# Paired down columns: the order of block rests, of the last tile's leftovers and of the additions onto x

## The diff under test

DVE makes the block rests of the first down pair ahead of the leftovers. `gate_second(b)`, the two `update`s and `f_lo(b)` go into the first pair, behind `c22`, `ug1`, `x1` and `x22`; `f_hi_of_pair(b)` on ACT goes behind the first `p1(behind(n))`. `c22` of a down pair writes its sum over the copy U3B in place of GS, so that it need not wait for `x11`; `x22` reads U3B, and the next `u3` waits for `x22`. `x11` and `x12` (264 columns each) become one `x1` of 528 columns at the pair's end.

```diff
@@ pair_steps
-        sums.append(("ug2", b))
+        if j == 2:
+            sums.append(("ug2", b))
         for n in paired(j):
             if n == paired(j)[0]:
                 gates.append(("p1", n))
             gates += [("u2", n), ("u3", n), ("p1", behind(n))]
-            sums += [("c11", n), ("x11", n), ("c22", n), ("ug1", n), ("x22", n), ("c12", n), ("x12", n)]
+            sums += [("c11", n), ("c22", n)] + [("ug2", b)] * (n == paired(j)[0])
+            sums += [("ug1", n), ("x22", n), ("c12", n), ("x1", n)]
@@ ACT, u3
-                        act.wait_ge(pair_sum, sum_at(q, "c22", before(n)))
+                        act.wait_ge(pair_sum, sum_at(q, "x22" if before(n) >= PAIRED else "c22", before(n)))
@@ ACT, ffn2, the down stage
                         hi_block()
                         hi_block()
-                        f_hi_of_pair(b)
                         hi_block()
                         ev.up(2)
                         p1(paired(j)[0])
@@
                             u3(n)
                             hi_block()
                             p1(behind(n))
+                            if n == paired(j)[0]:
+                                f_hi_of_pair(b)
                             hi_block()
                             hi_block()
                             hi_block()
@@ DVE, c22
-                    if n >= PAIRED:
-                        dve.wait_ge(pair_sum, sum_at(q, "x11", n))
-                    nc.vector.tensor_tensor(GS[:, 0:HALF] if n >= PAIRED else whole(n)[:, HALF:TALL], banks2(n)[1], U3B[:, :],
+                    nc.vector.tensor_tensor(U3B[:, :] if n >= PAIRED else whole(n)[:, HALF:TALL], banks2(n)[1], U3B[:, :],
                                             ALU.add).then_inc(pair_sum, 1)
@@ DVE, onto_x
-                    c = paired_column(n) % KT + (name in ("ug1", "x22"))
-                    xm = x[:, c, 0:HALF] if name in ("x11", "ug1") else x[:, c, HALF:TALL]
+                    c = paired_column(n) % KT
                     if name == "ug1":
                         dve.wait_ge(blk_done, base + PLACE2["A22", n] + 1)
-                        part = banks2(n)[0]
+                        xm, part = x[:, c + 1, 0:HALF], banks2(n)[0]
+                    elif name == "x22":
+                        dve.wait_ge(pair_sum, sum_at(q, "c22", n))
+                        xm, part = x[:, c + 1, HALF:TALL], U3B[:, :]
                     else:
-                        dve.wait_ge(pair_sum, sum_at(q, "c" + name[1:], n))
-                        part = GS[:, HALF:TALL] if name == "x12" else GS[:, 0:HALF]
+                        dve.wait_ge(pair_sum, sum_at(q, "c12", n))
+                        xm, part = x[:, c, :], GS[:, :]
@@ DVE, ffn2, the down stage
                         f_sum_lo(0, xh0)
-                        gate_second(b)
                         lo_block()
                         f_sum_lo(1, xh0)
-                        update(KT * j)
+                        lo_block()
                         lo_block()
                         f_sum_lo(3, xh0)
-                        update(KT * j + 1)
-                        lo_block()
                         for n in paired(j):
+                            lead = n == paired(j)[0]
                             c11(n)
                             lo_block()
-                            if n == paired(j)[0]:
-                                f_lo(b)
-                            onto_x("x11", n)
                             lo_block()
                             lo_block()
                             lo_block()
                             c22(n)
+                            if lead:
+                                gate_second(b)
                             lo_block()
                             onto_x("ug1", n)
+                            if lead:
+                                update(KT * j)
                             lo_block()
                             onto_x("x22", n)
+                            if lead:
+                                f_lo(b)
                             c12(n)
                             lo_block()
-                            onto_x("x12", n)
+                            onto_x("x1", n)
+                            if lead:
+                                update(KT * j + 1)
```

More of the change, by code:

```diff
@@ L2322, in c11 @@
                     if RANK2[n]:
-                        dve.wait_ge(pair_sum, sum_at(q, "x22" if before(n) >= PAIRED else "ug1", before(n)))
+                        dve.wait_ge(pair_sum, sum_at(q, "x1" if before(n) >= PAIRED else "ug1", before(n)))
                     nc.vector.tensor_tensor(GS[:, 0:HALF], banks2(n)[2], P1B[:, RANK2[n] % 2, :], ALU.add).then_inc(pair_sum, 1)
@@ L2342, in c12 @@
                     if RANK2[n]:
-                        dve.wait_ge(pair_sum, sum_at(q, "x12" if before(n) >= PAIRED else "ug2", before(n)))
+                        dve.wait_ge(pair_sum, sum_at(q, "x1" if before(n) >= PAIRED else "ug2", before(n)))
                     dve.wait_ge(pair_gate, gate_at(q, "u2", n))
```

## The program it belongs to

```python
def swiglu(x, w_gate, w_up, w_down):
    return (jax.nn.silu(x @ w_gate) * (x @ w_up)) @ w_down
# D_MODEL = 1024, D_FF = 2816, 528 tokens, float32
h = h + 0.5 * swiglu(rmsnorm(h, g[l, 0]), ffn_w_gate[l, 0], ffn_w_up[l, 0], ffn_w_down[l, 0])
```

## Where the time went without the edit

| | us |
|---|---|
| median of 3 runs | 3681.64 (3680.84 to 3685.06) |
| profiled execution, its own time | 3678.66 |
| its span, first to last instruction | 3676.6 |
| PE busy | 3598.6 (98%), mean granted clock 0.998 |
| DVE busy | 2757.8 (75%) |
| ACT busy | 1722.6 (47%) |
| POOL busy | 934.1 (25%) |

### Its profile

The page is one execution under the profiler, slowest core; times in us unless marked ns, Lnnn a source line. Parts: engine busy times, 40 slices in busy tenths (PEclk is TensorE's granted clock), DMA queues, the critical chain, the costliest instruction groups (busy, mean ns, idle before and its releaser), DMA issues.

```text
span 3676.6 us, 64756 instructions
## 1 busy us (share of the span) xinstructions
PE 3598.6 (98%) x24230; PEld 3270.6 (89%) x24230; DVE 2757.8 (75%) x3944; ACT 1722.6 (47%) x3001; POOL 934.1 (25%) x757
## 2 busy tenths in 40 slices
PE   8999999999999999999999999999999999999999
PEld 5778888677888889999998999999999999899998
DVE  4677763566777389995667699989998466769997
ACT  3544332345433255554235555555555423646554
POOL 1121110012111025540003035543553000304552
PEclk9999999999999999999999999999999999999999
DMA  3122233212222323332110233232323212032333
GB/s 118 47 75 69 97 97 102 84 47 75 70 97 95 105 86 98 104 99 89 64 64 30 69 103 98 98 110 92 103 93 104 84 58 70 18 104 87 98 98 109
DMA packets 107211, 313.35 MB, mean 85 GB/s; under 512 B 30048, under 2 KB 32224, under 8 KB 106688
## 3 DMA queue, kind: packets, MB, share of 16 engines
q1 hardware_dynamic: 106384, 304.60, 25.7%
q0 software_dynamic: 560, 5.09, 0.4%
HBM read 307.48 MB, written 2.10 MB: 84 GB/s over the span
## 4 chain that ended last, share of the span: by engine, by line
PE 87%; issue 6%; DVE 3%; POOL 2%; ACT 2%; DMA 1%; SPq 0%; POOLq 0%; DVEq 0%; ACTq 0%
PE acc L3155 34%; PE misc L3749 29%; PE acc L3770 5%; PE acc L3324 3%; PE misc L3155 2%; PE misc L4164 1%; PE acc L3666 1%; PE acc L3713 1%; PE acc L3234 1%; POOL probs_hi L2959 1%; PE acc L3864 1%; PE acc L3307 1%; PE acc L3786 1%; PE misc L3941 1%; PE misc L3365 1%
## 5 line engine op out<-in xcount | busy, mean ns | idle before, releaser
L795 ACT CAST w_hi<-stage 128x1024 fp32r<-128x1024 f32 x290 | 303.1, 1045 | 713.8 <-PE acc L3155 584.7
L1690 DVE TENSOR_TENSOR w_lo<-stage,w_hi 128x1024 fp32r<-128x1024 f32 x290 | 396.2, 1366 | 206.2 <-ACT w_hi L795 200.3
L3155 PE MATMUL acc<-x_hi,w_hi 128*128 128x264 f32 (+1 forms) x1984 | 544.3, 327 | 4.2 <-DVE w_lo L1690 3.5
L3155 PE MATMUL acc<-x_lo,w_hi 128*128 128x264 f32 (+1 forms) x1984 | 539.9, 325 | 0.0
L3155 PE MATMUL acc<-x_hi,w_lo 128*128 128x264 f32 (+1 forms) x1984 | 538.2, 324 | 0.0
L2288 DVE TENSOR_TENSOR w_lo<-s_blocks,w_hi 128x512 fp32r<-128x512 f32 x416 | 410.1, 987 | 13.4 <-ACT w_hi L1258 10.2
L2288 DVE TENSOR_TENSOR w_lo<-stage,w_hi 128x512 fp32r<-128x512 f32 (+1 forms) x392 | 352.6, 903 | 38.8 <-ACT w_hi L1258 37.9
L3155 PEld LDWEIGHTS acc<-x_hi,w_hi 128*128 128x128 f32 x1984 | 332.3, 189 | 45.5 <-issue 8.7
L3749 PE MATMUL misc<-t_hi,w_hi 128*128 128x264 f32 x1280 | 367.5, 287 | 1.5 <-ACT u_part L1285 1.5
L3749 PE MATMUL misc<-t_hi,w_lo 128*128 128x264 f32 x1280 | 363.3, 284 | 0.0
L3749 PE MATMUL misc<-t_lo,w_hi 128*128 128x264 f32 x1280 | 362.3, 283 | 0.0
(11 more groups left out here) (495 smaller groups left out, 9202.8 us busy)
## 6 DMA issues: line engine op xcount, KB each, us to landing
stage<-weights SPq DMA_DIRECT2D x568, 512.0 KB, 3.3
rotary_decay<-tables POOLq DMA_DIRECT2D x2, 2048.0 KB, 8.3
x<-x_in SPq DMA_DIRECT2D x4, 512.0 KB, 8.0
lse_rows<-lse_columns SPq DMA_DIRECT2D x128, 0.5 KB, 2.0
rotary_masks<-tables SPq DMA_DIRECT2D x2, 784.0 KB, 4.5
out<-x SPq DMA_DIRECT2D x8, 132.0 KB, 1.9
out<-x SPq DMA_DIRECT2D x8, 124.0 KB, 1.8
params<-params SPq DMA_DIRECT2D x2, 279.0 KB, 3.6
```

The costliest lines, as they stand in the source:

```text
L795: nc.scalar.copy(whi[(p + turn[0]) % 2][:, :], stage[p][:, :]).then_inc(hi_ready, 1)
L1690: nc.vector.tensor_tensor(wlo[w][:, :], stage[p][:, :], whi[w][:, :].bitcast(F32), ALU.subtract).then_inc(lo_ready, 1)
L3155: ins = mm(ps[:, b, 0:tn], ww, act_[:, kt, t0:t0 + tn], start=start and n == 0 and q == 0, stop=stop and n == last and q == 2)
```

## Forecast, written ahead of the run

The prediction took VectorE's full queue to bound the paired stages. It summed 1.16 us to A11'' and 0.25 at the stage's end to 1.41 x 8 = +11.3 on 3681.64, giving 3692.9 us, range 3681 to 3701.

## Timing with the edit

New time over old: 1.0045, so close to no change.

| | before | after |
|---|---|---|
| median of six runs each, us | 3680.56 (3674.66 to 3685.06) | 3695.24 (3693.48 to 3698.59) |
| ratio, 95% interval | | 1.0045 (1.0034 to 1.0056) |
| profiled execution, its own time | 3678.66 | 3698.03 |
| its span | 3676.6 | 3695.9 |
| mean granted clock | 0.998 | 0.996 |

The change made the kernel slower by 14.7 us between the medians; 11.3 were forecast. The last row is worked out from the timelines of PE: from the first matmul of the first pair's A11 to the first matmul of S3 of the next tile. Over eight stages that is 2.25 x 8 = 18.0 of the 19.4 us by which the two profiled executions differ, so the cost lies in the stages.

A forecast was written before the change was run, and what follows sets the result against it.

The forecast's parts named there:

- The bound: First down pair: VectorE's queue is full, busy 23.27 of 23.34 us; its late block rests cause PE stalls of 2.30 per stage.
- The first half: First pair up to S4: S3's 1.23 us stall goes; A11' starts 1443.34 (wanted 1442.95), A22 1445.04, S4 1446.58.
- whoever waits gets it next: Port shared by VectorE's SBUF instructions and POOL's adds: the waiting one goes next; a POOL add holds it 1.15 us.
- The round trip: First pair: casts queue behind `f_hi` on ACT, VectorE idles 1.31 us; S1' stalls 2.56, A11'' starts 1.16 later.
- S3 starts 0.25 later still: Stage's end: `x1`, 0.28 longer than `x12`, precedes the next tile's `c11`, delaying S3 by 0.25, to 1.41 us per stage.
- pairs two and three run at PE's pace: Behind A11'': lost time has put slack between VectorE and PE, so the later two pairs add no loss.
- rival 4: Behind each new stall: PE's clock halves for one product, 1.46 us more each, 11.7 in all, 3705 us; chance 0.03.
- The sum: Whole kernel: 1.41 us for each of eight stages, +11.3 on the median 3681.64, gives 3692.9 us.
- reordering without a loss: Paired stages: the `f_hi` wait is absorbed, stalls only move from S3 and A22 to S1' and A11''; 3680 to 3685; chance 0.18.
- the faster one: Paired stages: `c12` done by 1451.0, S1' does not wait, all 2.30 x 8 come back; 3663 us; chance 0.10.
- POOL ahead of `x1`: Down stage: POOL's add gets the port before the merged addition, +2.5 us per stage, 3702 us; chance 0.05.

## Afterwards

### Why the prediction was right, and where its size was off

**The bound.** DVE's full queue as the limit of the first pair: right, and shown by bringing `c12` forward, where the same lateness came out at other waits.

**The first half.** S3 and A22 start without a wait, as forecast for S3; for A22 and A11' small waits (0.24 and 0.39 by the walk) were forecast and did not come. One of 0.47 ahead of S4 came instead. The step that failed is "whoever waits gets it next": POOL's add was issued at 1440.25 and waited while a rest held the port until 1440.68, but `f_sum_lo`, started at 1440.60, went first, and the add ended at 1443.00, 1.15 behind `f_sum_lo`. Only the order changed, not the sum: `c22` was forecast at 1446.06 + 1.43 = 1447.49 in the times of after and ran at 1447.47.

**The round trip.** Right to 0.1 us, step by step: `gate_second` 1.16 (1.17 forecast), `f_hi` 0.04 behind its end and the cast 0.54 behind that, the rest of S2' at 1450.19 (1448.80 + 1.43 = 1450.23), `f_lo` 1.77, `c12` at 1454.52 (1454.55), S1' at 1455.00 (1455.07) with a label of 2.28 (2.40), A11'' +1.18 (+1.16). `f_hi` behind the casts gave all of it back up to A11'' (+20.47, before +20.50), so this cause is shown and not only read.

**The stage's end: the term that was mis-sized.** "S3 starts 0.25 later still" took 0.28 for the longer `x1` and little else. In the first stage of after it costs 0.72 behind A11'' (1.90 - 1.18); it cost 0.65 when done alone in before, and it is gone at equal clock when undone in after (19.41, before 19.40). By the rows, S3 is late by 0.34: 1478.87 - 1478.08 - 0.12 = 0.67 behind the matmul before it, against 0.17 + 0.16 = 0.33 in the earlier trace rows. What was left out there: `c11` must now wait for the end of the instruction right ahead of it: it starts 0.13 behind `x1`'s end (1475.74 + 1.79 = 1477.53, then 1477.66), where in the earlier trace rows it started 0.07 before `x12`'s end (1472.90 + 1.51 = 1474.41, then 1474.34). That is 0.2 behind pair two and again behind pair three (in the first pair an update stands between).

And the step "pairs two and three run at PE's pace" failed: S4'' waits 0.28 for `c22''`, and its second matmul starts 0.23 behind its first instead of 0.12, so 0.39 in all; 0.34 + 0.39 = 0.73. Ahead of `c22''` stands the rest of tile 9's A12. It took 1.67 in after, having waited 0.25 for its cast, and 0.69 in before. A POOL add started just ahead of it in after and just behind it in before; the first two lines are of after, the other two of before:

```profile
1470.04 1.29 POOL L3110 TENSOR_TENSOR s_blocks<-stage,s_blocks 128x512 f32<-128x512 f32 x1 [1.83 <-DVE w_lo L2291]
1470.21 1.67 DVE L2291 TENSOR_TENSOR w_lo<-stage,w_hi 128x512 fp32r<-128x512 f32 x1 [0.25 <-ACT w_hi L1260]
...
1467.61 0.69 DVE L2288 TENSOR_TENSOR w_lo<-stage,w_hi 128x512 fp32r<-128x512 f32 x1
1467.63 1.82 POOL L3104 TENSOR_TENSOR s_blocks<-stage,s_blocks 128x512 f32<-128x512 f32 x1 [2.18 <-DVE w_lo L2288]
```

Since DVE idles there, the late `c11''` is not what holds `c22''` up. It may be the missing `x11`, without which DVE makes the rest that releases the add before that cast is done. This was not tried by itself, but it fits the runs: with x1 alone in before the rest takes 1.67 as well, and with x1 split, where `x11` stands there again, it takes 0.68 (second stage) and S4'' does not wait.

**The clock**, rival 4, held to be unlikely at 0.03, came in half of the stages and at half of its price. Windows of after, 11 us from ahead of S1' on (length, PE, PEld, DVE, ACT, POOL, granted clock, DMA share, GB/s); four of the eight, the others are alike:

```profile
1453.00:1464.00 11.00, 8.43 (x67) 8.24 (x68) 10.15 (x16) 4.28 (x9) 6.51 (x5) 1.00 0.26 84
1584.00:1595.00 11.00, 9.41 (x64) 9.41 (x65) 9.87 (x16) 3.55 (x8) 5.18 (x4) 0.84 0.30 93
...
2400.00:2411.00 11.00, 9.84 (x68) 9.84 (x69) 9.79 (x17) 3.66 (x7) 5.40 (x5) 0.84 0.30 95
...
3580.00:3591.00 11.00, 9.07 (x72) 8.89 (x73) 10.07 (x17) 3.67 (x8) 6.52 (x5) 1.00 0.30 97
```

Stages 1, 3, 5 and 8 keep 1.00 and are 41.79 to 41.83 long; stages 2, 4, 6 and 7 have 0.84 and are 42.48 to 42.51. So a drop costs 0.7 here, 2.8 us in all. The evidence against it, a 2.05 us wait that left the clock alone, was a single case: in five of the ten kernels' traces a drop follows that same wait (last section), and four of the eight waits of 2.3 left the clock alone too. In the kernel with `c12` first the wait is gone and so is the drop, as here in its fourth stage, and all eight windows of that kind show 1.00:

```profile
2396.00:2407.00 11.00, 8.97 (x69) 8.60 (x70) 10.06 (x16) 4.05 (x8) 6.52 (x5) 1.00 0.27 95
```

**The sum.** 1.18 to A11'' and 0.72 behind it make 1.9 x 8 = 15.2 at the upper clock, with 2.8 of the clock 18.0 between the profiles; 11.3 were forecast. The medians differ by 14.7, and 3695.24 lies inside the range (3681 to 3701). Of the 3.4 by which the medians' difference exceeds the forecast, the mis-sized end alone would make (0.72 - 0.25) x 8 = 3.8. How many stages lost the clock in the executions that were not profiled is not recorded, so its share in the median stays open. It was luck that the time came out only 2.3 above the 3692.9 forecast: over six runs the median of before is 1.1 lower than the one that the forecast was added to. **The rivals:** reordering without a loss falls, since DVE idles 1.22 behind `f_hi`; the faster one falls at `c12`, where it was said to decide; POOL ahead of `x1` did not occur in the first pair, of which the rival spoke (0.70 at 1456.22); at the stage's end it did (1.79, as long as a blocked `f_lo`), but `x12` had been behind POOL as well (1.51), so it cost nothing more there.

### What to carry to other kernels

Moving work behind the urgent part of a full queue pays only if nothing in the moved work sends the queue on a round trip: look at which other engine's in-order list the moved producer feeds, and put that consumer behind what the first engine needs next. Leftovers with far deadlines belong where the queue has idle time, and a merged instruction does not belong right ahead of a copy that the bottleneck waits for: here it saved 0.06 of the queue's time per pair and lost 0.57 per stage of three pairs. Count the cost of a stage at its last wait; a wait that vanishes under one name often returns under another, as sixteen waits for rests did here for one copy.

### What was not expected of the hardware

**TensorE's clock after a wait of 2.3 us.** In the fourth stage PE had multiplied back to back, stood idle for 2.27 until 2401.16, and ran at first as ever (0.29 a matmul); by 2403.13 a matmul took 0.42 and starts were 0.22 apart instead of 0.12, and at 2405.71, with no wait between, it took 0.28 again. The granted clock is 0.50 from 2402.25 to 2405.60, the lower level (1.2 GHz), and 1.00 ahead of that, the higher (2.4 GHz). So in this stage the clock fell only when the wait was over. In the sixth stage with x1 split it fell inside the wait, which ended at 2767.77: the first window below (columns as in those of the clock above) has PE idle at 0.50. Of 16 waits of about 2.3 us in two kernels (after, and x1 split) eight came with a drop; of the waits of at most 1.4 with `c12` first and of 1.1 with `f_hi` behind the casts none (1.00 in all eight stages of each).

The wait of 2.05 us in the earlier trace rows stands ahead of everything that the change touches, and it is 2.04 or 2.05 in all ten traces. In five of them the clock stays up behind it, as in before (1.00) and after; in the other five it drops, as with `c12` first (the second window):

```profile
2767.45:2767.76 0.31, 0.00 (x0) 0.00 (x0) 0.31 (x2) 0.00 (x0) 0.31 (x1) 0.50 0.00 0
...
1325.00:1335.00 10.00, 7.95 (x51) 7.58 (x50) 9.79 (x23) 4.53 (x11) 1.82 (x2) 0.83 0.16 54
```

One trace therefore says little on whether a wait of this length costs the clock. The Trainium skill (TensorE: Matmul & The Clock Gate, Part 1: The HAM clock gate) says that the moment at which the clock rises varies from run to run; these ten traces show that whether it falls at all does so too.

**An add that waits for the port does not always come next**, as above: issued at 1440.25, the port free at 1440.68, passed by an instruction started at 1440.60. The Trainium skill (SBUF — State Buffer, SBUF: two separate sides) gives the port to whichever of the two starts first; the row shows the one that was issued later going first. What decides was not tried.

**The price of a wait on one's own last result.** DVE instructions overlap by 0.08; with a wait for the one right ahead the next starts 0.13 behind its end, 0.2 later, at the end of the stage in after and with `x1` alone in before, and not where `x1` was split.
